# Splitting the output projection's first weight tiles one attention step later

## What was changed

The first split moves from step 0 to step 1 on ScalarE and on VectorE. The second moves from the step of the late tile's copy (step 1 in layers 1 and 2) to step 2. The order of instructions within a step stays; at step 1 of layers 1 and 2 the first split now stands ahead of the late tile's copy on ScalarE.

```diff
 # ScalarE
-                    if n == 0 and A.late:
+                    if n == 1 and A.late:
                         split_next(A.late.t0)
                     if n == A.evac_at:
                         act.wait_ge(S.tile_done, A.late.t0 + 1)
...
                         last.then_inc(S.tile_free, 1)
-                        if lead_next[A.late.t0 + 1]:
-                            split_next(A.late.t0 + 1)
+                    if n == 2 and A.late and lead_next[A.late.t0 + 1]:
+                        split_next(A.late.t0 + 1)
                     if n in A.mix_at:
                         mixed(A.mix_at[n])
 # VectorE
-                    if n == 0 and A.late:
+                    if n == 1 and A.late:
                         split(A.late.t0 + 1, (A.late.t0 + 1) % 2, DC)
-                    if n == A.evac_at and lead_next[A.late.t0 + 1]:
+                    if n == 2 and A.late and lead_next[A.late.t0 + 1]:
                         split(A.late.t0 + 2, A.late.t0 % 2, DC)
```

## What the kernel has to compute

```python
def diff_attn(q, k, v, lam):                      # layers 1 and 2, 4 heads
    s = jnp.einsum("bqhmd,bkhmd->bhmqk", q, k) * (B_QK_DIM ** -0.5)
    p = jax.nn.softmax(s, axis=-1)
    a = p[:, :, 0] - lam * p[:, :, 1]
    return jnp.einsum("bhqk,bkhd->bqhd", a, v)

def mixer_merge(pa, o, pc, P, lam_init):
    ...
    return jnp.concatenate([ya, yb, yc], axis=-1) @ P["w_out"]

# layer 3: dense attention (8 heads), neighbourhood attention (8 heads)
y = _merge_heads(jnp.concatenate([ya, yb], axis=1)) @ w_out
```

## Where the time went without the edit

| | |
|---|---|
| median of 3 runs | 3547.92 us (3546.38 to 3549.28) |
| profiled execution | 3551.77 us, span 3550.0 us |
| TensorE busy | 3381.0 us (95%) |
| VectorE busy | 2032.3 us (57%) |
| ScalarE busy | 1309.9 us (37%) |
| GpSimd busy | 432.3 us (12%) |
| chain that ended last | TensorE 83%, VectorE 8%, ScalarE 5% |
| all weight splits | ScalarE 367, 393.1 us; VectorE 367, 458.0 us |

### Its profile

One profiled execution on the slowest core, in us unless ns is written; L12 is line 12 of the kernel. 1 busy time (PEld: TensorE's weight loads), 2 busy tenths in 40 slices (PEclk: granted clock), 3 DMA queues, 4 the chain that ended last, 5 costly groups with the idle time before them and its releaser, 6 DMA issues.

```text
span 3550.0 us, 47152 instructions
## 1 busy us (share of the span) xinstructions
PE 3381.0 (95%) x18781; PEld 2748.2 (77%) x18781; DVE 2032.3 (57%) x3206; ACT 1309.9 (37%) x1980; POOL 432.3 (12%) x387
## 2 busy tenths in 40 slices
PE   7998999999999889999999889999999999999998
PEld 5775788888877667887887567888888866578886
DVE  3766456535557645868534756663555555564355
ACT  3346332212224444323234544321222545444233
POOL 2004450000000140000002541000000023200000
PEclk9999999999999999999999999999999999999999
DMA  5440133423312103646321111343342211123332
GB/s 179 142 137 19 46 56 127 131 94 131 125 59 72 48 7 104 197 155 204 100 62 39 25 42 56 118 130 96 125 130 67 57 37 32 32 77 100 97 100 73
DMA packets 477241, 321.86 MB, mean 91 GB/s; under 512 B 54872, under 2 KB 450558, under 8 KB 477024
## 3 DMA queue, kind: packets, MB, share of 16 engines
q1 hardware_dynamic: 467104, 304.13, 28.1%
q0 software_dynamic: 9920, 14.71, 1.6%
HBM read 313.20 MB, written 3.57 MB: 89 GB/s over the span
## 4 chain that ended last, share of the span: by engine, by line
PE 83%; DVE 8%; ACT 5%; issue 3%; DMA 1%; POOL 0%; DVEq 0%; SPq 0%; ACTq 0%; POOLq 0%
PE PS L1088 79%; PE PS L1418 3%; DVE CPROD L2770 2%; DVE TMP L2525 1%; ACT BIG L1947 1%; DVE HL L2509 1%; DVE TMP L3067 1%; ACT TMP L1870 1%; DVE ATT L2596 1%; ACT SPH L1735 0%; DVE CACC L2849 0%; DMA RAW<-in_w_in 0%; DMA XSTG<-in_x 0%; ACT HH L1873 0%; ACT PTR L1922 0%
## 5 line engine op out<-in xcount | busy, mean ns | idle before, releaser
L1088 PE MATMUL PS<-HH,SPH 128*128 128x512 f32 (+1 forms) x3424 | 1173.2, 356 | 31.2 <-ACT HH L1873 11.9
L1088 PE MATMUL PS<-HL,SPH 128*128 128x512 f32 (+1 forms) x3424 | 1133.3, 354 | 7.2 <-DVE HL L2509 6.5
L1088 PEld LDWEIGHTS PS<-HH,SPH 128*128 128x128 f32 x3424 | 650.6, 190 | 146.2 <-issue 35.3
L1088 PE MATMUL PS<-HH,SPL 128*128 128x512 f32 (+1 forms) x3424 | 737.9, 355 | 0.0
L1088 PEld LDWEIGHTS PS<-HL,SPH 128*128 128x128 f32 x3424 | 642.4, 190 | 100.0 <-DVE HL L2509 13.6
L2357 DVE TENSOR_TENSOR SPL<-RAW,SPH 128x1024 fp32r<-128x1024 f32 (+3 forms) x367 | 458.0, 1248 | 348.2 <-ACT SPH L1735 348.0
L1088 PEld LDWEIGHTS PS<-HH,SPL 128*128 128x128 f32 x3424 | 578.3, 190 | 97.7 <-issue 7.4
L1735 ACT ACTIVATE SPH<-RAW 128x1024 fp32r<-128x1024 f32 (+3 forms) x367 | 393.1, 1071 | 573.0 <-PE PS L1088 499.0
L1088 PE MATMUL PS<-MH,SPH 128*128 128x512 f32 (+1 forms) x1056 | 361.4, 355 | 0.8 <-ACT SPH L1735 0.8
L1088 PE MATMUL PS<-ML,SPH 128*128 128x512 f32 (+1 forms) x1056 | 358.7, 354 | 0.0
L2705 DVE SCALAR_TENSOR_TENSOR X<-PS,MOD,X 128x512 f32<-128x512 f32 (+1 forms) x144 | 95.3, 662 | 369.5 <-PE PS L1088 367.8
(11 more groups left out here) (342 smaller groups left out, 3480.6 us busy)
## 6 DMA issues: line engine op xcount, KB each, us to landing
MS<-in_mod_turned SPq DMA_DIRECT2D x144, 512.0 KB, 5.3
RAW<-in_l_w_up SPq DMA_DIRECT2D x88, 512.0 KB, 3.9
RAW<-in_w_gate SPq DMA_DIRECT2D x44, 512.0 KB, 4.2
RAW<-in_w_val SPq DMA_DIRECT2D x44, 512.0 KB, 4.2
RAW<-in_w_down SPq DMA_DIRECT2D x32, 704.0 KB, 4.6
RAW<-in_l_w_down SPq DMA_DIRECT2D x32, 704.0 KB, 4.5
RAW<-in_w_in SPq DMA_DIRECT2D x40, 512.0 KB, 4.7
MS<-in_w_mod SPq DMA_DIRECT2D x32, 512.0 KB, 4.6
```

Source lines behind the costliest of these rows:

```text
L1088: return pe.matmul(o, a, b, start=start, stop=stop)
```

## Measured

The edit hardly moved the run time (+0.15%).

The changed kernel took 3552.63 us (median of 20 runs), beside 3547.09 us (20 runs) of the kernel before: 1.0015 times as long, 95% interval 1.0009 to 1.0021. That is about 5.4 us more, within 0.2% but clear of zero, and above the top of the predicted range, 3550.5 us.

A forecast was written before the change was run, and what follows sets the result against it. TensorE was taken to set the time over the whole span, waiting at attention heads; the layers' -0.6 + 0.0 + 0.3 = -0.3 us, taken as -0.5, gave 3547.4 us, range 3543.5 to 3550.5.

The forecast's parts named there:

- Second layer: Second layer's head: without the first ScalarE copy at step 0, about 1.06 us earlier, of which -0.4 to -0.9 us is kept.
- The first steps: Second layer: step 1's exponentials and step 2's scores start about 1.06 us earlier; the late chunk's copy stays near 1223.40.
- the gain: Second layer: step 4's maxima take up their 0.66 us wait for TensorE and keep roughly 0.4 us.
- First layer: First layer's head: 1.22 us of VectorE work enter a busy stretch starting about 1.1 us earlier; -0.2 to +0.2 us.
- Third layer: Third layer's head: one split moves; maxima start about 0.4 us earlier, but 1.21 us exceeds a 0.51 us wait; about +0.3 us.
- the sum: Three layers' heads together: -0.6 + 0.0 + 0.3 = -0.3 us, taken as -0.5 us.
- the sentence on the other side: Every layer: moved subtractions collide with VectorE's mixing work, maxima 1.2 us late, TensorE's clock lower for some microseconds; 3553 us.

## Afterwards

### Why the prediction was wrong

**The measured cause.** The change makes the kernel about 5 us slower (3552.63 beside 3547.09 us) in two parts. The first is a delay in the heads, as the first steps of an attention are called here. A VectorE subtraction of 1.22 us that had stood in idle time now lies, in the first two layers, where VectorE works without a break. The second split's subtraction now stands directly ahead of the subtraction that makes the low half of a mixing result (the mixing subtraction), which then takes 0.63 us longer. Step 4's maxima come 0.8 us late, and TensorE waits 1.44 + 3.69 us (first layer) and 1.44 + 3.23 us (second) where it had waited 1.94 + 1.92 and, at the full clock, 1.95 + 1.47. This fixed part is 0.82 + 0.82 + 0.57 = 2.2 us over the three heads, by the starts of the same TensorE instructions in the traces (the second layer's compared at 2.4 GHz).

The rest goes with TensorE's clock, which falls to 1.2 GHz in or behind such waits. It does so in the heads of the kernel before too, and not each time: in the profiled execution after, it fell in the first layer's head and not in the second's. Over the traces of all variants, eight heads with moved splits stood at 1.2 GHz for 4.7 us on average, four heads as before for 1.8 us. The mean granted clock of the runs went from 0.9911 to 0.9890; among runs of one kernel, 0.001 less clock goes with 1.8 us more time (a straight line through 140 runs of eight kernels, with a level for each kernel), so 0.0021 is 3.8 us by estimate. At equal clock the same line leaves 1.2 us for the change, with a standard error of 0.6, so the division into 2.2 us and the rest is good to about 1 us. With 12 dummy matmuls in each of the two long waits, the clock was back at 0.9909 and the kernel at 1.0007 times the time of before (0.9998 to 1.0016).

**Second layer, forecast at -0.4 to -0.9 us: wrong sign.** The first steps were right: the ScalarE copy of 1.06 us left the chain, and the copy of the late tile stayed where it was (1227.05 less the 3.64 us between the traces is 1223.41, forecast 1223.40). But the gain was to be kept because step 4's maxima had waited 0.66 us for TensorE. That wait was read from one execution in which the scores ahead of it ran at the low clock, 2.43 us for eight matmuls instead of 1.56. In the trace of a kernel whose second layer is unchanged, where this head ran at 2.4 GHz, these maxima did not wait at all, and against that head the changed one is 0.82 us late.

**First layer, forecast at -0.2 to +0.2 us: 0.82 us.** It was seen that VectorE had no wait there and that 1.22 us come in. The start was 0.94 us earlier, near the 1.1 us forecast. What was missed is the price of the neighbour: the mixing subtraction behind the moved one took 1.58 us instead of 0.95.

**Third layer, forecast at +0.3 us: 0.57 us.** The sign was right. The weighing of a map on VectorE behind the moved subtraction took 1.07 us, where the same operation had taken 0.62. That price of 0.45 us moves along with the subtraction: in the kernel before it fell on the weighing behind the old place (1.07 us at 1914.64). So 1.66 us and not 1.21 us went behind the maxima.

**The step that failed most: the sum held only schedule.** It put the change at -0.3 to -0.5 us. It held nothing for the clock, without a reason, and named it only in the sentence on the other side (3553 us, close to what was measured), above its own range. Both parts of that sentence happened: the subtractions met the mixing work, though for 0.8 us and not 1.2 in each of the first two layers, and the clock was lower, by some 3 to 4 us of time. In the first layer's head TensorE waits in either kernel, 5.7 us before (1.48 + 0.37 + 1.94 + 1.92) and 6.5 us after (0.53 + 0.88 + 1.44 + 3.69); the total grew by the fixed loss, but most of it was gathered into one wait. The Trainium skill, page "TensorE: Matmul & The Clock Gate", section "HAM oscillation — how this bites in real kernels", says that a wait between groups of matmuls can throttle the clock, so that the next group starts slow. By that rule the change loses more than its delay. The trace agrees in the first layer, with scores of 2.93 us instead of 1.56 behind the 3.69 us, and not in the second, with scores of 1.56 us behind 3.23 us.

**The loss is not tied to one of the two splits.** With the first split alone moved, so that both subtractions stand ahead of step 3's maxima, the kernel was as slow, 1.0016 times (1.0007 to 1.0025), with a wait of 3.04 us one step earlier. With the second alone moved, 1.0008 (0.9999 to 1.0017), and the wait was 3.69 us although the work between the maxima of steps 2 and 4 was the same: VectorE idled for 0.42 us ahead of step 3's maxima and paid 0.63 us for the two neighbours behind them. With both moved in the first layer alone, 1.0009; in the other two alone, 1.0008; these intervals reach from about nothing to the whole loss, and that it is spread over the heads rests on the traces. In the kernel before, the first subtraction had stood in a time when VectorE was idle, 2.52 us of it, and cost the chain only the ScalarE copy ahead of it.

**What stays open.** The heads do not account for the whole lower clock. Two moved heads stood some 6 us longer at 1.2 GHz than two as before, by the averages above, which is 0.0008 of mean clock (an estimate from few heads) and not 0.0021. Where the rest arises was not separated: the trace after also stood at 1.2 GHz for 13.7 us behind the first layer's attention, where the trace before stood 3.4 us, but a kernel with an unchanged first layer showed 10.2 us there. Dummy matmuls in the waits of the kernel before were not run. Its heads stand at 1.2 GHz for a time too, and the padded heads did not at all, so a part of what the dummies gave back may not be the change's.

### What to carry to other kernels

Work moved out of an idle time into a stretch where its engine never waits costs its time there, even if it leaves the chain at its old place; count the operations of that engine between two maxima before and after, and which of them become neighbours. Where TensorE waits anyway, look at how the waits are distributed: the heads here with one wait of 3.0 to 3.7 us stood at 1.2 GHz for 4.7 us on average, those as before, whose waits were at most 1.95 us, for 1.8 us. And a wait read from one trace may belong to that execution's clock: look at the granted clock of the stretch before a gain is built on it.

### What was not expected of the hardware

A VectorE operation on two SBUF tensors that follows directly on a split's subtraction, beside a running GpSimd operation, took 0.63 us longer in each trace that had such a pair: the mixing subtraction 1.58 us instead of 0.95 in the first layer and 1.31 instead of 0.68 in the second, and the two subtractions in a row 2.98 us, where two of 1.22 less their overlap are 2.35. The Trainium skill, page "GPSIMD Engine Reference", section "1. Specifications", says that GpSimd shares its SBUF interfaces with VectorE and contends with VectorE instructions that have two SBUF inputs. The traces agree: GpSimd's weighing took 4.08 us beside VectorE's subtractions and 2.21 us beside idle VectorE, and where it took 2.20 us beside a weighing on VectorE (kernel before, at 301.45), that one took 1.58 us instead of 1.02. Why the extra time behind a subtraction is always 0.63 us, no run here shows.

The granted clock differs between executions of one kernel: the 54 runs of the kernel before had mean clocks of 0.988 to 0.994 and lay between 3539.58 and 3554.76 us, a range wider than the whole effect of this change.
